# First transposes inside the last strip, next strips from the input's high half, one low half on GpSimd

**Profiler page.** The page is one execution under the profiler, slowest core; times in us unless marked ns, Lnnn a source line. Parts: engine busy times, 40 slices in busy tenths (PEclk is TensorE's granted clock), DMA queues, the critical chain, the costliest instruction groups (busy, mean ns, idle before and its releaser), DMA issues.

```text
span 1589.6 us, 30962 instructions
## 1 busy us (share of the span) xinstructions
PE 1542.5 (97%) x10555; PEld 1359.0 (85%) x10555; DVE 1193.6 (75%) x2322; ACT 863.2 (54%) x1323; POOL 263.7 (17%) x110
## 2 busy tenths in 40 slices
PE   7899999999999999999999999999999999999998
PEld 6777888899878887898899999988888888878887
DVE  7987888725788887666599853499999999975555
ACT  7765444568754445755556566455555444444553
POOL 2001000165100001100468856500000000000000
PEclk9999999999999999999999999999999999999999
DMA  6134565533465555423445555555554555555554
GB/s 226 54 101 162 188 191 192 185 133 120 146 200 187 187 194 172 146 93 107 172 160 173 172 186 183 187 171 172 172 172 161 176 173 177 172 172 195 190 196 146
DMA packets 72557, 264.67 MB, mean 167 GB/s; under 512 B 8080, under 2 KB 8336, under 8 KB 72112
## 3 DMA queue, kind: packets, MB, share of 16 engines
q1 hardware_dynamic: 71744, 261.00, 49.7%
q10 hardware_dynamic: 752, 2.83, 0.5%
HBM read 262.75 MB, written 1.05 MB: 166 GB/s over the span
## 4 chain that ended last, share of the span: by engine, by line
PE 86%; DVE 3%; ACT 2%; issue 1%; DMA 0%; ACTq 0%; DVEq 0%; SPq 0%
PE ps L550 17%; PE ps L639 11%; PE ps L640 10%; PE ps L651 10%; PE ps L554 9%; PE ps L538 7%; PE ps L542 6%; PE ps L539 6%; PE ps L1085 2%; PE ps L584 1%; PE ps L586 1%; PE ps L592 1%; DVE arena L1687 1%; DVE w_lo L1687 1%; ACT w_hi L1176 1%
## 5 line engine op out<-in xcount | busy, mean ns | idle before, releaser
L1176 ACT ACTIVATE w_hi<-ring 128x1024 fp32r<-128x1024 f32 x489 | 515.8, 1057 | 338.0 <-PE ps L651 206.7
L1687 DVE TENSOR_TENSOR w_lo<-ring,w_hi 128x1024 fp32r<-128x1024 f32 x388 | 473.1, 1220 | 95.3 <-ACT w_hi L1176 81.1
L2544 POOL TENSOR_TENSOR w_lo<-ring,w_hi 128x1024 fp32r<-128x1024 f32 x101 | 255.1, 2537 | 751.3 <-DVE w_lo L1687 379.6
L550 PE MATMUL ps<-hT,w_hi 128*128 128x512 f32 x1216 | 308.9, 395 | 3.5 <-DVE hT L1725 2.6
L639 PE MATMUL ps<-w_hi,halves_hi 128*128 128x512 f32 x688 | 271.5, 395 | 2.5 <-DVE w_lo L1687 1.9
L640 PE MATMUL ps<-w_hi,halves_lo 128*128 128x512 f32 x688 | 268.7, 391 | 0.0
L550 PEld LDWEIGHTS ps<-hT,w_hi 128*128 128x128 f32 x1216 | 220.8, 189 | 47.7 <-issue 3.0
L538 PE MATMUL ps<-hT,w_hi 128*128 128x256 f32 x984 | 247.7, 289 | 6.1 <-DVE hT L1725 4.0
L539 PE MATMUL ps<-hT,w_hi 128*128 128x256 f32 x984 | 243.2, 284 | 0.0
L538 PEld LDWEIGHTS ps<-hT,w_hi 128*128 128x128 f32 x984 | 189.8, 193 | 11.3 <-issue 7.7
L539 PEld LDWEIGHTS ps<-hT,w_hi 128*128 128x128 f32 x984 | 190.1, 193 | 0.0
(11 more groups left out here) (301 smaller groups left out, 1587.9 us busy)
## 6 DMA issues: line engine op xcount, KB each, us to landing
ring<-in_strips SPq DMA_DIRECT2D x489, 512.0 KB, 3.4
const<-in_const SPq DMA_DIRECT2D x1, 1352.0 KB, 11.5
x_s<-in_x SPq DMA_DIRECT2D x2, 512.0 KB, 4.3
arena<-in_rel ACTq DMA_DIRECT2D x1, 1024.0 KB, 5.7
arena<-in_keys ACTq DMA_DIRECT2D x1, 1024.0 KB, 6.7
out<-x_s SPq DMA_DIRECT2D x4, 256.0 KB, 2.3
arena<-in_ssm_bc SPq DMA_DIRECT2D x1, 512.0 KB, 6.6
arena<-in_ssm_b SPq DMA_DIRECT2D x1, 512.0 KB, 7.8
```

What stands on the lines that cost most here:

```text
L550: pe.matmul(bank, w[0][:, c * P:(c + 1) * P], hT[:, c].rearrange("p s t -> p (s t)"), start=c == 0, stop=False, skip_group_check=True)
L1176: sc.activation(w_hi[:, n % RING, :], ring[:, n % RING, :], ACT.Copy).then_inc(high_ready, 1)
L1687: return ve.tensor_tensor(o, a, b, op)
L2544: po.tensor_tensor(w_lo[:, n % RING, :], ring[:, n % RING, :], w_hi[:, n % RING, :].bitcast(F32), ALU.subtract).then_inc(low_ready, 1)
```

**Starting point.**

| what | value |
|---|---|
| median of three runs | 1588.44 us |
| profiled execution: its span | 1589.6 us |
| mean granted TensorE clock, whole span | 0.993 |
| granted clock, 128.6 to 130.6 us | 0.50 |
| TensorE matmul busy | 1542.5 us (97%) |
| VectorE, ScalarE, GpSimd busy | 1193.6, 863.2, 263.7 us |
| chain that ended last: TensorE, VectorE, ScalarE | 86%, 3%, 2% |
| one weight low half on VectorE, on GpSimd (mean) | 1220 ns, 2537 ns |
| 256-column matmuls in the chain, one after the other at full clock | 0.12 us each |

**Reference program.**

```python
def rmsnorm(x, g):
    xf = x.astype(jnp.float32)
    y = xf * lax.rsqrt(jnp.mean(xf * xf, axis=-1, keepdims=True) + EPS)
    return (y * g.astype(jnp.float32)).astype(x.dtype)
...
        x = x + mixed
        hn = rmsnorm(x, ffn_norm[layer])
        x = x + (jax.nn.silu(hn @ ffn_w_gate[layer]) * (hn @ ffn_w_up[layer])) @ ffn_w_down[layer]
```

**Modification.** Five edits. (1) In layers 1 to 3 the transposes of the first token tile run inside and right behind the preceding layer's last strip, and the banks they write change, as do those of layers 4 and 5. (2) An MLP's first gate and up strips run as a pair: all products with the input's high half first, then those with its low half. (3) The first value strips of the odd layer do the same within each half. (4) The semaphores of the input's halves count chunks, not pairs of chunks. (5) The low half of each MLP's last strip is made by GpSimd, not VectorE. The bank of the widened scale becomes 2 in place of 0. The core of the diff:

```diff
+NORM_BANKS = [(0, 1, 2, 3)] + [(5, 7, 0, 1)] * 4 + [(7, 4, 0, 1)]
...
-        def norm_bank(i, c):
-
-
-            return (5, 4, 6, 7)[c] if i == 5 else 4 + c
+        def norm_at(i, c):
+
+            bank = NORM_BANKS[i][c // 2]
+            return ps[:, bank, (c % 2) * T:(c % 2 + 1) * T]
...
-                if fresh is not None and c % 2 == 0:
-                    pe.wait_ge(hT_low, 4 * fresh + c // 2 + 1)
+                if fresh is not None:
+                    pe.wait_ge(hT_low, KC * fresh + c + 1)
+
+            def high_input_ready(fresh, c):
+
+                if fresh is not None:
+                    pe.wait_ge(hT_high, KC * fresh + c + 1)
...
+            def strip_pair(banks, ws, fresh):
+
+                first, second = banks
+                for c in range(KC):
+                    cols = slice(c * P, (c + 1) * P)
+                    high_input_ready(fresh, c)
+                    pe.matmul(first[:, 0:T], ws[0][0][:, cols], hT_hi[:, c, :], start=c == 0, stop=False,
+                              skip_group_check=True)
+                    if c == 0:
+                        low_halves(ws[0])
+                    pe.matmul(first[:, 0:T], ws[0][1][:, cols], hT_hi[:, c, :], start=False,
+                              stop=c == KC - 1, skip_group_check=True)
+                    pe.matmul(second[:, 0:T], ws[1][0][:, cols], hT_hi[:, c, :], start=c == 0, stop=False,
+                              skip_group_check=True)
+                low_halves(ws[1])
+                for c in range(KC):
+                    pe.matmul(second[:, 0:T], ws[1][1][:, c * P:(c + 1) * P], hT_hi[:, c, :], start=False,
+                              stop=c == KC - 1, skip_group_check=True)
+                for bank, w in zip(banks, ws):
+                    for c in range(KC):
+                        input_ready(fresh, c)
+                        mm = pe.matmul(bank[:, T:2 * T], w[0][:, c * P:(c + 1) * P], hT_lo[:, c, :],
+                                       start=False, stop=c == KC - 1, skip_group_check=True)
+                    mm.then_inc(strip_done, 1)
...
+                    def times_high(a, c, part):
+                        cols, tok = slice(c * T, (c + 1) * T), slice(a * P, (a + 1) * P)
+                        return pe.matmul(ps[:, b, a * T:(a + 1) * T], (hT_hi, hT_lo)[part][:, 4 * half + c, tok],
+                                         w[0][:, cols], start=half == 0 and a == 0 and c == 0 and part == 0,
+                                         stop=False, skip_group_check=True)
+
+                    if fresh is None:
+                        for a in range(NT):
+                            for c in range(4):
+                                times_high(a, c, 0)
+                                times_high(a, c, 1)
+                    else:
+                        for c in range(4):
+                            high_input_ready(fresh, 4 * half + c)
+                            for a in range(NT):
+                                times_high(a, c, 0)
                         for c in range(4):
                             input_ready(fresh, 4 * half + c)
-                            cols, tok = slice(c * T, (c + 1) * T), slice(a * P, (a + 1) * P)
-                            o = ps[:, b, a * T:(a + 1) * T]
-                            pe.matmul(o, hT_hi[:, 4 * half + c, tok], w[0][:, cols],
-                                      start=half == 0 and a == 0 and c == 0, stop=False, skip_group_check=True)
-                            pe.matmul(o, hT_lo[:, 4 * half + c, tok], w[0][:, cols], start=False, stop=False,
-                                      skip_group_check=True)
+                            for a in range(NT):
+                                times_high(a, c, 1)
                     low_halves(w)
...
-            def raw_norm(i):
-
-                for a in range(NT):
-                    for c in range(KC):
-                        if c % 4 == 0:
-                            pe.wait_ge(x_ready, 4 * (i - 1) + 2 * a + c // 4 + 1)
-                        at = (c % 2) * T + a * P
-                        mm = pe.transpose(ps[:, norm_bank(i, c // 2), at:at + P], x_s[:, a, c * P:(c + 1) * P],
-                                          ident)
-                        if a == NT - 1 and c % 2:
-                            mm.then_inc(turned, 1)
+            def turn_x(i, a, b):
+
+                pe.wait_ge(x_ready, 4 * (i - 1) + 2 * a + b + 1)
+                for c in range(4 * b, 4 * b + 4):
+                    mm = pe.transpose(norm_at(i, c)[:, a * P:(a + 1) * P], x_s[:, a, c * P:(c + 1) * P], ident)
+                    if a == NT - 1:
+                        mm.then_inc(turned, 1)
...
                 if i in SCALED_OUT:
-                    raw_norm(i)
+                    for b in range(2):
+                        turn_x(i, NT - 1, b)
                     return
                 for a in range(NT):
...
-            def rows(w, hi, lo, first, last):
+            def rows(w, hi, lo, first, last, turn=None):
...
                             mm.then_inc(part_done, 1)
+                        if turn in SCALED_OUT and a and not b:
+                            turn_x(turn, 0, 0)
...
                 mm.then_inc(strip_done, 1)
+                if turn in SCALED_OUT:
+                    turn_x(turn, 0, 1)
...
-                gate_up(base, 4, fresh=STAGE_OF[name])
+                strip_pair((ps[:, 4, :], ps[:, 6, :]), (split(base), split(base + 1)), STAGE_OF[name])
                 widen_scale(STAGE_OF[name])
...
-                    for c in range(KC // 2):
-                        sc.wait_ge(turned, 4 * i + c + 1)
-                        for cc in range(2):
-                            ins = sc.activation(hT_hi[:, 2 * c + cc, :],
-                                                ps[:, norm_bank(i, c), cc * T:(cc + 1) * T], ACT.Copy,
-                                                scale=prm(NORMS[i], 2 * c + cc, 2 * c + cc + 1))
-                        ins.then_inc(hT_high, 1)
+                    for c in range(KC):
+                        sc.wait_ge(turned, KC * i + 2 * (c // 2) + 2)
+                        sc.activation(hT_hi[:, c, :], norm_at(i, c), ACT.Copy,
+                                      scale=prm(NORMS[i], c, c + 1)).then_inc(hT_high, 1)
...
-                    for c in range(KC // 2):
-                        ve.wait_ge(hT_high, 4 * i + c + 1)
-                        for cc in range(2):
-                            j = 2 * c + cc
-                            ins = ve.scalar_tensor_tensor(out=hT_lo[:, j, :],
-                                                          in0=ps[:, norm_bank(i, c), cc * T:(cc + 1) * T],
-                                                          scalar=prm(NORMS[i], j, j + 1),
-                                                          in1=hT_hi[:, j, :].bitcast(F32), op0=ALU.mult,
-                                                          op1=ALU.subtract)
-                        ins.then_inc(hT_low, 1)
+                    for c in range(KC):
+                        ve.wait_ge(hT_high, KC * i + 2 * (c // 2) + 2)
+                        ve.scalar_tensor_tensor(out=hT_lo[:, c, :], in0=norm_at(i, c),
+                                                scalar=prm(NORMS[i], c, c + 1),
+                                                in1=hT_hi[:, c, :].bitcast(F32), op0=ALU.mult,
+                                                op1=ALU.subtract).then_inc(hT_low, 1)
...
                 combine(at + 1, FC - 1)
-                low(at + 3)
...
-            po.wait_ge(low_ready, AT[("odd", "v", 0)])
-            lows(("odd", "v", 0), ("odd", "v", 7))
+            po.wait_ge(low_ready, AT[("mlp0", "down", FC - 1)])
+            lows(("mlp0", "down", FC - 1), ("odd", "v", 7))
...
-            po.wait_ge(low_ready, AT[("mix", "if", 0)])
-            lows(("mix", "if", 0), ("mix", "qa", 1))
+            po.wait_ge(low_ready, AT[("mlp1", "down", FC - 1)])
+            lows(("mlp1", "down", FC - 1), ("mix", "qa", 1))
```

More of the change, by code:

```diff
@@ L544, in strip_fm, with strip_wide @@
                 mm.then_inc(strip_done, 1)
-            def strip_wide(bank, w, fresh=None):
+            def strip_wide(bank, w):
                 for c in range(KC):
-                    input_ready(fresh, c)
                     pe.matmul(bank, w[0][:, c * P:(c + 1) * P], hT[:, c].rearrange("p s t -> p (s t)"),
@@ L611, in widen_scale @@
                 for a in range(NT):
-                    mm = pe.matmul(ps[:, 0, a * P:(a + 1) * P], ones, scale_diag[:, a, :], start=True, stop=True)
+                    mm = pe.matmul(ps[:, 2, a * P:(a + 1) * P], ones, scale_diag[:, a, :], start=True, stop=True)
                 mm.then_inc(scale_wide, 1)
@@ L624, in norm @@
                     for c in range(KC):
-                        at = (c % 2) * T + a * P
-                        mm = pe.matmul(ps[:, norm_bank(i, c // 2), at:at + P], x_s[:, a, c * P:(c + 1) * P],
```

(18 more changed lines are left out.)

**After the run.** Change in run time: +0.31%.

The changed kernel is slower: 1591.97 us (median of 12 runs) against 1587.57 us (12 runs of the kernel before beside them), a ratio of 1.0031 with a 95% interval of 1.0022 to 1.0040. 1582 us had been forecast. The twelve times lie in two groups, seven from 1590.3 to 1592.7 us at a mean granted clock of 0.991 to 0.995 and five from 1594.4 to 1595.4 us at 0.989 to 0.990, and the profiled execution, 1594.74 us, is one of the second group.

A forecast was written before the change was run, and what follows sets the result against it. At layer handovers the chain that ended last was taken as TensorE work, so saved waits reach the end. 1.9 + 3.2 + 1.3 + 0.5 = 6.9 us off 1588.4 gave 1582 us, likely between 1578 and 1586.

The forecast's parts named there:

- it ends at 308.8, before TensorE is free. I take off 1.9 us.: MLPs' last strips: GpSimd's low half, begun at 306.28 in the first MLP, is ready in time, saving TensorE's 1.9 us wait.
- The other side that was named: Last strips held 1.1 us longer by late GpSimd, early strips waiting for the next high half: 1590.6 us; chance of slower 0.04.
- The strips that begin with the high half: First handover, strips after a norm: TensorE starts on the input's high half near 123.95, ending near 129.8; 3.2 us saved.
- the value strips: Odd layer's first value strips: reordering saves TensorE's wait of 1.3 us.
- At the third handover nothing is saved: Into the second MLP: ScalarE issues loads until 446.88, and the scale copy at 449.19 follows from that, not the matmuls.
- The transposes: Handovers: TensorE does the same sixteen before ScalarE's first chunk is ready, only in another order; zero saved.
- the waits per chunk: At the other norms, waiting per chunk saves two matmuls of 0.12 us in each of two: 0.5 us.

**Why the prediction was wrong.**

**The main cause.** The change is slower because GpSimd, making three weight low halves in a row at the end of each MLP, holds up three VectorE operations in a row that TensorE's last strip waits for. Moving the low half of each MLP's last strip to GpSimd, and nothing else, cost the kernel before 9.0 us (1597.46 against 1588.50 us). The rest of the change, with that half put back on VectorE, gained 4.9 us (1583.61 against 1588.50). Together that is +4.1 us; the change measured +4.4 (1591.97 against 1587.57). That the sum closes so well is partly luck, for executions also differ elsewhere. In the traces the two MLP ends and the handovers behind them are 11.5 us longer with only the half moved than in the kernel before (6.1 and 5.4 us), but between 675 and 700 us, far from the change, the mean granted clock is 1.00 in that trace and 0.86 in the one before.

**The step that failed: "it ends at 308.8, before TensorE is free. I take off 1.9 us."** The prediction let GpSimd make this half because it would be ready before TensorE wanted it, and took off TensorE's whole wait. The half did come in time: in the changed kernel GpSimd began it at 303.15, and one such half takes 2.5 us, so it was there at about 305.6, when TensorE came free at 305.95. But the prediction priced GpSimd's operation as if VectorE beside it ran on unchanged. VectorE's last activation steps took 4.36 and 2.31 us where they had taken 0.89 and 0.29, TensorE idled 5.3 us before the strip where it had idled 1.0, and most of the strip's 12 matmuls then ran at a granted clock of 0.51 (1.2 of 2.4 GHz), 0.43 us apart instead of 0.23. In the changed kernel's trace this made the last strip 2.7 us longer in the first MLP (6.19 us, against 3.45 with the half on VectorE, four moved transposes included in both) and 1.9 in the second (4.89 against 2.99). Saving 1.9 us was forecast; 9.0 us were lost.

The view that would have told it was at hand in the trace of before, in the handover after the second MLP (timeline): two VectorE products by a scalar of one form (`scale_diag`), the first while GpSimd made two halves, the second after them.

```profile
626.33 2.76 DVE L1687 TENSOR_TENSOR x_s<-x_s,ps 128x512 f32<-128x512 f32 x4 [1.12 <-PE ps L642]
...
629.25 0.16 DVE L1736 RECIPROCAL stat<-stat 128x1 f32<-128x1 f32 x1 [0.16 <-ACT stat L1216]
629.45 0.66 DVE L1737 TENSOR_SCALAR scale_diag<-const,stat 128x128 f32<-128x128 f32 x1
630.83 0.29 DVE L1737 TENSOR_SCALAR scale_diag<-const,stat 128x128 f32<-128x128 f32 x1
...
625.29 4.73 POOL L2544 TENSOR_TENSOR w_lo<-ring,w_hi 128x1024 fp32r<-128x1024 f32 x2 [185.56 <-DVE w_lo L1687]
```

The first, 0.66 us instead of 0.29, ended at 630.11, right after GpSimd's end at 630.02. Just before it, with GpSimd running, four residual additions with an operand in PSUM took their usual 0.69 us each and a reciprocal of 128x1 values its usual 0.16, although the latter works from SBUF to SBUF. So not every operation on SBUF is held up; in these traces it is those with two SBUF inputs, the cast and the product by a scalar, and a glance at the residual additions misleads.

The Trainium skill has this under "SBUF — State Buffer", section "Who interferes with whom": a VectorE instruction with two SBUF inputs contends with a GpSimd instruction that reads SBUF, a VectorE copy, cast or tensor_scalar can contend with GpSimd in a two-port mode, and whichever issues first holds the shared ports for its whole instruction while the other blocks fully. The traces agree in the times: with one GpSimd half in the way, one VectorE step grew by 1.44 us and the next were normal; with three, the three steps ended 2.5 and 2.3 us apart, about the length of one GpSimd half. The ports themselves, and the mode of an operation, no trace shows.

**The other side that was named** (GpSimd starts late and holds both strips 1.1 us longer, 1590.6 us) had nearly the right time, but by luck: its mechanism is another, and the half was not late. With the half still on GpSimd, but GpSimd pausing after it until VectorE was done, the kernel took 1584.89 us.

**The strips that begin with the high half: right in kind, the first size partly by luck.** 3.2 us were forecast for the first handover, from letting TensorE start on the input's high half and not wait for its low half. From the first residual addition (VectorE's first addition to `x_s`) to the scale copy (VectorE's copy of the widened scale) it took 13.75 us before and 10.23 after, 3.5 less. About 1.5 us of that is the clock: the kernel before stood at a granted clock of 0.50 from 128.0 to 130.6 us, longer than the 2 us that the prediction read, while the run with only the low half moved has the old strip order and a clock of 1.00 there, and took 12.24 us. The order by itself thus saved about 2.0 us. For the value strips 1.3 us were forecast; the same stretch, behind the first MLP, went from 11.74 to 10.58 us with the half back on VectorE, 1.2 less.

**"At the third handover nothing is saved": wrong, by 1.2 us.** Into the second MLP the same stretch took 12.41 us before and 11.20 with the half on VectorE. The prediction read ScalarE's three load issues, which end before its next weight high half at 446.88, as a fixed bound. In that execution the third issue took 1.90 us; in the changed kernel and in the four variants measured after it, it took 0.45 to 0.46, and with the old strip order and the short issue VectorE's scale copy waited 1.21 us for TensorE (timeline, third handover, the kernel before with only the low half moved):

```profile
454.58 0.42 DVE L1749 COPY scale_diag<-ps 128x256 f32<-128x256 f32 x1 [1.21 <-PE ps L612]
```

One long issue in one execution had hidden a TensorE bound: with the old order and the short issue the stretch still took 12.26 us.

**The transposes and the waits per chunk: right as far as the traces go.** Zero was forecast for moving the transposes; with the first four put back behind the strip the kernel took 1583.69 us, against 1583.61 with them inside it (both with the half on VectorE), and ScalarE began the next input 3.15 and 3.17 us after the first residual addition. The 0.5 us forecast for waiting per chunk in two norms were not tried alone; in one of the two, behind the second MLP, the stretch from the first residual addition to the first matmuls with a weight low half went from 11.10 to 10.86 us, the 0.24 us of two matmuls.

Without the low half's term the forecast was 5.0 us, and 4.9 were measured. That the two agree so well is luck in part: in the traces the third handover gave 1.2 us that were not forecast, and the strip order in the first gave 1.2 less than forecast. The sign of the outcome failed by one term, the low half's.

**What to carry to other kernels.**

Before work goes to GpSimd because it will be ready in time, look at what VectorE does in the same microseconds: here an addition and a multiplication with two SBUF inputs, a cast and a product by a scalar, all from SBUF to SBUF, ended only after the GpSimd operation that ran beside them, and a queue of GpSimd operations held them up one after another. Where such an operation lies on the way to TensorE, let GpSimd wait on a semaphore until VectorE has passed, or leave the work on VectorE: 1584.89 and 1583.61 us here, against 1591.97 with the queue. Count with it the half clock at which TensorE may come back from such a wait: it made the last strips 1.7 to 2.7 us longer in the four places traced here, each behind a wait of 5.3 us.

Read a bound in more than one execution before a term is put at nothing for it: one long load issue cost the forecast 1.2 us here.

**What the runs showed of the hardware that was not expected.**

- VectorE's cast of 128x256 values took 0.29 us alone and 2.31 us beside GpSimd; its 128x512 operation with one operand in PSUM took 0.69 us either way.
- It goes the other way too: behind the second MLP, in the kernel before, a VectorE addition of 128x2048 values with two SBUF inputs (637.01, its usual 2.26 us) began 0.26 us after a GpSimd half, and there it was the half that was long, 4.79 us instead of 2.4.
- The clock is not the same in every execution at the same place: with the same strip order the first handover showed a granted clock of 0.50 from 128.0 to 130.6 us in the kernel before and none of it with only the low half moved, where eight low-half matmuls took 1.10 us and not 1.91. From 675 to 700 us, where TensorE was busy throughout and the change does nothing, the mean was 0.86 to 0.88 in four traces (the kernel before, the changed kernel, and it with the half back on VectorE, with and without the transposes moved) and 1.00 in two (only the half moved; GpSimd pausing).
- The same load issue on ScalarE, the third of three in a row, took 1.90 us in one execution and 0.45 to 0.46 in five others.
